# Two layers (attention, Conformer convolution) on eight cores: tap products split differently among the engines, means squared on ScalarE, one group of scale products moved, stores in pairs

### What is the reference?

```python
shift, scale, gate = split(silu_c @ mod_w[i] + mod_b[i], 3)
h = x * (1 + scale) + shift
# i == 0: out = diff_attention(h, hc)   i == 1: out = conformer(h)
x = layer_norm(ALPHA * x + gate * out, ln_g[i], ln_b[i])

def conformer_conv_mixer(h, w_in, dw_w, dw_b, ln_g, ln_b, w_out):
    a, g, z = jnp.split(h @ w_in, 3, axis=-1)
    y = a * jax.nn.sigmoid(g)
    y = depthwise_conv_centered(y, dw_w, dw_b)      # 31 taps for each channel
    y = jax.nn.silu(layer_norm(y, ln_g, ln_b))
    return (y * jax.nn.silu(z)) @ w_out
```

### What does the change do?

`TAPS_DVE` (15, then 2 for each tile) is gone: VectorE makes the first 22 taps of tile 0, GpSimd none of it; in tiles 1 to 7 GpSimd makes the first 17 or 18 taps, VectorE none, and ScalarE the rest (9 in tile 0, then 14, 13, ..., 13, 14; before 7 and then 12). In all three layer norms ScalarE squares the mean out of PSUM, VectorE subtracts the mean out of PSUM from the first pair, and a copy of the mean is made later. The silu of the first four z tiles moves ahead of the second square root. In the last norm the final tiles are divided otherwise, and stored two in one DMA. In the attention's first stage the scale products of tile 7 are put behind the value steps of tile 4 (before: behind the key step of tile 5).

```diff
-            if kt + 2 < KT:
+            if kt + 2 < KT - 1:
                 pe.wait_ge(mod_ready, 2 * kt + 3)
                 scale(kt + 2)
...
             for tile in range(VHALF - 1):
                 value_step(kt, tile, ps[:, value_banks[tile], 0:PAIR])
+            if kt == KT - 4:
+                pe.wait_ge(mod_ready, 2 * KT - 3)
+                scale(KT - 1)
...
-    TAPS_DVE = (15,) + (2,) * (KT - 1)
-    FIRST_ACT = (24,) + (19,) * (KT - 1)
+    FIRST_ACT = (22, 17, 18, 18, 18, 18, 18, 17)
...
-    FIN_ACT, FIN_POOL, FIN_DVE = (0, 1, 2, 4), (3, 5), (6, 7)
-    OUT_ORDER = (0, 1, 3, 2, 6, 5, 7, 4)
+    FIN_ACT, FIN_POOL, FIN_DVE = (0, 1, 2, 3), (4, 5), (6, 7)
+    OUT_PAIRS = (0, 2, 6, 4)
...
+        def wide_product(engine, t):
+            engine.wait_ge(*((mult_done, 1) if t == 0 else (pool_done, t)))
...
+            sp.dma_start(out[:, kt:kt + 2, :], fin[:, kt:kt + 2, :]).then_inc(out_done, 16)
...
+        def mean_square(by_sq, mean, came, squared):
+            act.wait_ge(came, 1)
+            nc.scalar.activation(by_sq, mean, ACT.Square).then_inc(squared, 1)
+        def copy_mean(by, mean, first_centred, copied):
+            act.wait_ge(first_centred, 1)
+            nc.scalar.activation(by, mean, ACT.Copy).then_inc(copied, 1)
...
+        gates(0)
         load_table(1, ACT.Sqrt)
         square(KT - 1)
+        mean_square(own_shift_sq, ps[:, 5, 0:OWN], cshift_ready, cshift_done)
...
+        mean_square(own_shift_sq, ps[:, 5, 0:OWN], fshift_ready, fshift_done)
         act.wait_ge(fvar_done, 1)
         nc.scalar.activation(own_rstd, own_var, ACT.Sqrt, bias=eps[:]).then_inc(fstd_done, 1)
+        copy_mean(own_shift, ps[:, 5, 0:OWN], fcentred, fshift_done)
...
-        for t in range(KT):
+        for t in range(1, KT):
             pool.wait_ge(glu_done, t + 1)
             if t >= 2:
                 pool.wait_ge(conv_done, t - 1)
-            tap_product(nc.gpsimd, t, TAPS_DVE[t], FIRST_ACT[t] - TAPS_DVE[t]).then_inc(pool_done, 1)
+            tap_product(nc.gpsimd, t).then_inc(pool_done, 1)
...
-        def variance(mean, by, by_sq, out_var, mean_sq, shifted, came, came_sq, done):
-            dve.wait_ge(came, 1)
-            nc.vector.tensor_copy(by, mean).then_inc(shifted, 1)
-            dve.wait_ge(shifted, 1)
-            nc.vector.tensor_mul(by_sq, by, by).then_inc(shifted, 1)
-            dve.wait_ge(shifted, 2)
+        def variance(by_sq, out_var, mean_sq, squared, came_sq, done):
+            dve.wait_ge(squared, 1)
             dve.wait_ge(came_sq, 1)
             nc.vector.tensor_sub(out_var, mean_sq, by_sq).then_inc(done, 1)
...
         for ct in range(KT):
-            tap_product(nc.vector, ct, 0, TAPS_DVE[ct]).then_inc(mult_done, 1)
+            if ct == 0:
+                dve.wait_ge(glu_done, 1)
+                tap_product(nc.vector, 0).then_inc(mult_done, 1)
             if ct + 1 < KT:
                 glu(ct + 1)
...
-            dve.wait_ge(mult_done, ct + 1)
             dve.wait_ge(prod_done, act_taps(ct + 1))
-            dve.wait_ge(pool_done, ct + 1)
+            wide_product(dve, ct)
...
-        centre_pair(conv, 0, own_shift, OWN, ccentred)
+        centre_pair(conv, 0, ps[:, 5, 0:OWN], OWN, ccentred)
+        nc.vector.tensor_copy(own_shift, ps[:, 5, 0:OWN]).then_inc(cshift_done, 1)
```

More of the change, by code:

```diff
@@ L1157, in vcol, with tap_product @@
             return vec[:, base + kt:base + kt + 1]
[L1159 to L1164, removed]
+        def tap_product(engine, t):
+            n = FIRST_ACT[t]
+            row = y[:, t % 2, 0:OWN]
+            windows = bass.AP(row.tensor, row.offset, [row.ap[0], [1, OWN], [1, n]])
+            return engine.tensor_mul(prod[:, t % 2, :, 0:n], windows,
+                                     taps[:, t, 0:n].unsqueeze(1).broadcast_to([P, OWN, n]))
+        def wide_product(engine, t):
+            engine.wait_ge(*((mult_done, 1) if t == 0 else (pool_done, t)))
         def final_tile(engine, kt):
@@ L1190, in on_sync @@
             sp.dma_start(unit[:, n % RING, :], io["w_f"][2 * HEADS + u]).then_inc(unit_in[n % RING], 16)
-        for kt in OUT_ORDER:
+        for kt in OUT_PAIRS:
             for done, tiles in ((fin_done, FIN_ACT), (fin_pool, FIN_POOL), (fin_dve, FIN_DVE)):
                 if kt in tiles:
-                    sp.wait_ge(done, tiles.index(kt) + 1)
-            sp.dma_start(out[:, kt, :], fin[:, kt, :]).then_inc(out_done, 16)
-        sp.wait_ge(out_done, 16 * KT)
+                    sp.wait_ge(done, tiles.index(kt) + 2)
+            sp.dma_start(out[:, kt:kt + 2, :], fin[:, kt:kt + 2, :]).then_inc(out_done, 16)
+        sp.wait_ge(out_done, 16 * len(OUT_PAIRS))
     def on_tensor(pe):
@@ L1379, in on_scalar @@
             nc.scalar.activation(sq[:, kt, :], res[:, kt, :], ACT.Square).then_inc(sq_done, 1)
-            for early in ((0, 1), (2, 3), (4, 5), (6, 7))[kt - HALF]:
+            for early in ((0, 1, 2), (3, 4, 5), (6,), (7,))[kt - HALF]:
                 raw_tile(early)
+        mean_square(shift_sq[:], ps[:, 3, 0:WIN], shift_ready, shift_done)
         act.wait_ge(set_done, 2)
@@ L1384, in on_scalar @@
         nc.scalar.activation(rstd[:], var[:], ACT.Sqrt, bias=eps[:]).then_inc(std_done, 1)
+        copy_mean(shift[:], ps[:, 3, 0:WIN], centred, shift_done)
         load_table(0, ACT.Sigmoid)
@@ L1441, in on_scalar @@
         for kt in range(KT):
-            if kt in (0, HALF):
-                gates(kt // HALF)
+            if kt == HALF:
+                gates(1)
             act.wait_ge(cscaled, PIECE_OF[kt] + 1)
@@ L1475, in sum_squares, with centre_half @@
                 nc.gpsimd.tensor_add(total, total, x[:, kt, :]).then_inc(summed, 1)
-        def centre_half(x, by, n, root, done):
+        def centre_half(x, by, n, copied, root, done):
+            pool.wait_ge(copied, 2)
             pool.wait_ge(root, 1)
@@ L1488, in on_gpsimd @@
         sum_squares(sq, WIN, sq_done, sq_summed)
-        centre_half(res, shift[:], WIN, std_done, centred_pool)
+        centre_half(res, shift[:], WIN, shift_done, std_done, centred_pool)
         pool.wait_ge(const_in, 32)
@@ L1506, in on_gpsimd @@
                                     cols[:, ABIAS, kt:kt + 1], ALU.mult, ALU.add).then_inc(x1_done, 1)
-        centre_half(conv, own_shift, OWN, cstd_done, ccentred_pool)
+        centre_half(conv, own_shift, OWN, cshift_done, cstd_done, ccentred_pool)
         for kt in range(1, KT, 2):
@@ L1512, in on_gpsimd @@
         sum_squares(csq, OWN, fsq_done, fsq_summed)
-        centre_half(last_row, own_shift, OWN, fstd_done, fcentred_pool)
+        centre_half(last_row, own_shift, OWN, fshift_done, fstd_done, fcentred_pool)
         for kt in FIN_POOL:
@@ L1594, in on_vector @@
                 accumulate(dev_sum[:], dev_sum[:], res[:, ot, :], dev_summed)
-        variance(ps[:, 3, 0:WIN], shift[:], shift_sq[:], var[:], ps[:, 6, 0:WIN], shift_done, shift_ready, var_ready,
-                 var_done)
+        variance(shift_sq[:], var[:], ps[:, 6, 0:WIN], shift_done, var_ready, var_done)
         dve.wait_ge(sq_done, 1)
         dve.wait_ge(pivoted, 2)
-        centre_pair(res, 0, shift[:], WIN, centred)
+        centre_pair(res, 0, ps[:, 3, 0:WIN], WIN, centred)
         dve.wait_ge(std_done, 1)
@@ L1605, in on_vector @@
         spread(res, 1, rstd[:], WIN, scaled)
+        dve.wait_ge(shift_done, 2)
         centre_pair(res, 1, shift[:], WIN, centred)
@@ L1637, in glu @@
                 dve.wait_ge(prod_done, act_taps(ct - 1))
-                dve.wait_ge(mult_done, ct - 1)
-                dve.wait_ge(pool_done, ct - 1)
+                wide_product(dve, ct - 2)
             nc.vector.tensor_mul(y[:, ct % 2, :], value_psum(ct), sig[:, ct % 2, :]).then_inc(glu_done, 1)
@@ L1645, in on_vector @@
         for ct in range(KT):
-            dve.wait_ge(glu_done, ct + 1)
-            if ct >= 2:
-                dve.wait_ge(conv_done, ct - 1)
-            tap_product(nc.vector, ct, 0, TAPS_DVE[ct]).then_inc(mult_done, 1)
+            if ct == 0:
+                dve.wait_ge(glu_done, 1)
+                tap_product(nc.vector, 0).then_inc(mult_done, 1)
             if ct + 1 < KT:
@@ L1658, in on_vector @@
                 terms = MEAN_SLOT + 1
-            dve.wait_ge(mult_done, ct + 1)
             dve.wait_ge(prod_done, act_taps(ct + 1))
-            dve.wait_ge(pool_done, ct + 1)
+            wide_product(dve, ct)
             nc.vector.tensor_reduce(conv[:, ct, :], prod[:, ct % 2, :, 0:terms], AX.X, ALU.add).then_inc(conv_done, 1)
             if ct == HALF:
+                dve.wait_ge(conv_done, HALF)
                 dve.wait_ge(chalf_ready, 1)
                 off_pivot(conv, slice(0, HALF), ps[:, 6, 0:OWN], OWN, cpivoted, PIVOT)
-        variance(ps[:, 5, 0:OWN], own_shift, own_shift_sq, own_var, ps[:, 7, 0:OWN], cshift_done, cshift_ready, cvar_ready,
-                 cvar_done)
+        variance(own_shift_sq, own_var, ps[:, 7, 0:OWN], cshift_done, cvar_ready, cvar_done)
         dve.wait_ge(csq_done, 1)
```

(10 more changed lines are left out.)

### What did one profiled run look like?

How to read it: one execution, slowest core, us unless ns; L and a number is a source line. 1 busy time by engine, 2 the same in 40 slices (tenths; PEclk the granted TensorE clock), 3 DMA queues, 4 the chain that set the end, 5 groups by cost and what they waited for, 6 DMA issues and landing times. The chain is left out here.

```text
span 482.8 us, 7901 instructions; the slowest of 8 cores (478.0 to 482.8 us)
## 1 busy us (share of the span) xinstructions
PE 456.4 (95%) x3148; PEld 418.2 (87%) x3148; DVE 333.6 (69%) x480; ACT 240.5 (50%) x424; POOL 131.1 (27%) x100
## 2 busy tenths in 40 slices
PE   6599999999999999999999999999999999998792
PEld 2598889889789889989988988998998999998792
DVE  1656667479879578597677858855758357999844
ACT  2634564337635425544454562552357238688532
POOL 0310421010520111151111133111102226998522
PEclk9999999999999999999999999999999999999897
DMA  7999971135194020348120039302009485875301
GB/s 196 327 333 342 287 255 44 45 130 175 48 305 172 1 87 1 126 152 291 45 87 2 1 130 302 135 1 88 1 3 327 174 301 198 254 240 190 126 1 43
DMA packets 20920, 72.04 MB, mean 149 GB/s; under 512 B 2706, under 2 KB 4114, under 8 KB 20756
## 3 DMA queue, kind: packets, MB, share of 16 engines
q1 hardware_dynamic: 20884, 71.54, 44.3%
HBM read 71.01 MB, written 0.52 MB: 148 GB/s over the span
## 5 line engine op out<-in xcount | busy, mean ns | idle before, releaser
L353 PE MATMUL keep_ps<-at_wv_hi,at_h_hi 128*128 128x256 f32 x320 | 92.0, 288 | 0.0
L353 PE MATMUL keep_ps<-at_wv_lo,at_h_hi 128*128 128x256 f32 x320 | 90.4, 282 | 0.0
L353 PE MATMUL keep_ps<-at_wv_hi,at_h_lo 128*128 128x256 f32 x320 | 90.4, 282 | 0.0
L863 DVE TENSOR_REDUCE at_peak<-keep_ps 79x1 f32<-79x1280 f32 x32 | 47.4, 1485 | 52.5 <-PE keep_ps L393 52.5
L662 ACT ACTIVATE at_prob<-keep_ps,at_peak 79x1280 f32<-79x1280 f32 x32 | 42.4, 1326 | 79.0 <-DVE at_peak L863 43.5
L353 PEld LDWEIGHTS keep_ps<-at_wv_hi,at_h_lo 128*128 128x128 f32 x320 | 61.6, 193 | 0.0
L353 PEld LDWEIGHTS keep_ps<-at_wv_hi,at_h_hi 128*128 128x128 f32 x320 | 60.9, 190 | 0.3
L353 PEld LDWEIGHTS keep_ps<-at_wv_lo,at_h_hi 128*128 128x128 f32 x320 | 60.7, 190 | 0.0
L795 POOL TENSOR_SCALAR at_prob<-at_prob,at_weight 79x1280 f32<-79x1280 f32 x16 | 21.3, 1334 | 142.3 <-DVE at_weight L872 142.0
L344 PE MATMUL keep_ps<-at_h_hi,at_wk_hi 128*128 128x512 f32 (+1 forms) x192 | 49.9, 369 | 6.9 <-issue 4.5
L344 PE MATMUL keep_ps<-at_h_lo,at_wk_hi 128*128 128x512 f32 (+1 forms) x192 | 48.7, 363 | 0.0
(11 more groups left out here) (199 smaller groups left out, 846.1 us busy)
## 6 DMA issues: line engine op xcount, KB each, us to landing
cf_unit<-in_w_f SPq DMA_DIRECT2D x40, 512.0 KB, 4.8
at_unit<-in_mod_t SPq DMA_DIRECT2D x32, 512.0 KB, 6.9
at_unit<-in_w_f SPq DMA_DIRECT2D x16, 512.0 KB, 4.2
sx_x<-in_x_t SPq DMA_DIRECT2D x8, 640.0 KB, 15.7
at_kv_raw<-in_w_k SPq DMA_DIRECT2D x8, 512.0 KB, 8.4
at_kv_raw<-in_w_v SPq DMA_DIRECT2D x8, 512.0 KB, 4.2
at_unit<-in_w_scale SPq DMA_DIRECT2D x6, 512.0 KB, 16.1
at_unit<-in_w_shift SPq DMA_DIRECT2D x4, 512.0 KB, 16.0
```

What stands on the lines that cost most here:

```text
L353: last = nc.tensor.matmul(out, h[:, kt, tok], w[:, kt // 4, cols], start=(kt == 0 and part == 0), stop=(kt == KT - 1 and part == 2))
L863: nc.vector.tensor_reduce(peak[0:QROWS, s:s + 1], score_banks(g, s), AX.X, ALU.max, negate=True).then_inc(peak_done, 1)
```

### How fast was the old version?

| what | value |
|---|---|
| time, median of 3 runs | 485.36 us (lowest 482.35) |
| time of the profiled execution | 484.88 us |
| its span on the slowest core | 482.8 us (cores 478.0 to 482.8) |
| PE busy | 456.4 us, 95% |
| DVE busy | 333.6 us, 69% |
| ACT busy | 240.5 us, 50% |
| POOL busy | 131.1 us, 27% |
| granted TensorE clock, mean | 0.989 to 0.990 on every core |
| VectorE tap reductions (L1662) | 8, mean 4.341 us |
| GpSimd tap products (L1163) | 8, mean 4.637 us |
| GpSimd's final tiles (L1167) | 2, mean 0.686 us |
| stores of the output | 8 of 64 KB, 1.6 us from issue to landing |

### What was expected?

TensorE, 95% busy, bounds the kernel, so only its idle time at the convolution can be won there. Gains of 3.0 + 0.2 + 0.9 + 0.3 = 4.4 us take 485.4 to 481.0 us, range 477.5 to 484.5.

### Faster or slower?

The edit saved 1.4% of the run time.

The changed kernel takes 477.15 us (median of 4 runs, 476.90 to 477.92) against 484.84 us for the kernel before (median of 4; 484.32 of the three compared): the ratio is 0.9856, 95% interval 0.9838 to 0.9874. On the 485.36 us of the table that ratio gives 478.4 us. The cores' spans in the profiled executions are 478.0 to 482.8 us before (mean 481.2) and 471.9 to 475.3 us after (mean 473.9).

The account below looks back on a forecast made before the run.

Parts of the forecast that it names:

- The two-tap product waits for GpSimd, and GpSimd's next product for it: Convolution: VectorE's tap product takes 0.88 us, ends 0.28 us behind GpSimd's, as if waiting; then the gate product, pitch about 5.2.
- The pitch becomes 4.95 us, with GpSimd back to back: Convolution: GpSimd's 18 taps cost 4.90 us, pitch about 4.95; ScalarE's 13 taps just under; six pitches win 1.9 us.
- The first reduction starts 1.3 us earlier: Convolution, first tile: 22 taps on VectorE at about 3.2 us; GpSimd no longer has nine taps behind VectorE's product.
- The last reduction ends 3.0 us earlier, all of it out of TensorE's idle time: End of convolution: last reduction about 3.0 us earlier, won from TensorE's 4.5 us of waits for VectorE's reductions.
- The moved scale products: 0.3 us, one wait of 0.46 filled: Scale products issued at another place may fill one TensorE wait of about 0.46 us, for a gain of 0.3 us.
- The end: 0.9 us from the stores: Kernel's end: eight stores issued in series over 4.07 us; four leave sooner, though GpSimd finishes tile 5 later: 0.9 us.
- The copy of the mean leaves the chain: 0.2 us: Kernel's end: the copy of the mean (0.29) leaves the chain, a hop to ScalarE comes in: 0.2 us.
- The other way, 486 us: Convolution: gate product waits for GpSimd or longer shares slow each other; pitch 5.4 us, last store waits for GpSimd: 486 us.

Follow-up runs that it names:

- the old end: Changed kernel with final tiles 0, 1, 2, 4 on ScalarE, 3 and 5 on GpSimd, and eight one-tile stores, as before; 478.77 us in a single execution.

### Why was the prediction right, and what it sized too small?

The forecast was 481.0 us, within 477.5 to 484.5, no change beyond 2% and 4.4 us of gain. Measured were 1.4% (7.0 us by the ratio, 7.2 by the medians of the compared executions). The direction and the class were right. By the ratio the time is 478.4 us, 0.9 inside the range; the median of 477.15 us lies 0.35 us under its lower end. So the range held only just, and the sum was too small.

The main cause of the measured outcome is the new division of the taps: with it alone the kernel before took 480.59 us instead of 484.65, and without it the changed kernel took 480.28 instead of 477.15. It gives 3.1 to 4.1 of about 7 us. It takes away VectorE's two-tap product, which stood until GpSimd's running product had ended and held up GpSimd's next one: the pitch of the reductions fell from 5.22 to 4.96 us.

- *The two-tap product waits for GpSimd, and GpSimd's next product for it.* Right. An extra product of 128 x 128 on VectorE with both operands in SBUF took 0.97 us and ended 0.14 us behind GpSimd's product, and all 48 such products, 0.36 to 0.99 us long, ended 0.13 to 0.16 us behind it; with one operand read from PSUM instead it took 0.28 us, and the kernel's pitch was 4.97 us instead of 5.27. The Trainium skill's page "SBUF — State Buffer", sections "SBUF: two separate sides" and "Who interferes with whom", states it: the port pair that VectorE and GpSimd share is "an exclusive lock, not a bandwidth split", and a VectorE instruction with two SBUF inputs contends with a GpSimd instruction that reads SBUF. The traces agree with both: GpSimd's product kept its 4.86 us, and the operand in PSUM took the wait away.
- *The pitch becomes 4.95 us, with GpSimd back to back.* Right: 4.96 us in the mean, 5.22 before. It is not even: 4.98, 4.80, 5.27, 4.77, 5.16, 5.15, 4.62. The longest one comes from ScalarE, which stood 0.48 us for the gated row and 0.95 us for TensorE's gate product, so that the fourth reduction began 0.76 us late; before, with one tap less on ScalarE, the fourth reduction began without a wait. So ScalarE's share isn't just under GpSimd's, as forecast: VectorE waited for ScalarE ahead of three reductions (0.46, 0.76 and 0.25 us) and for GpSimd ahead of three (0.28, 0.52 and 0.20). The fifth has the pivot's 0.68 us on VectorE in front of the gate product, and with this GpSimd starts its next product 0.5 us late, which makes the sixth long.
- *The first reduction starts 1.3 us earlier.* Mis-sized by 0.3: 1.6 us, from 12.76 to 11.13 us behind the raw products. VectorE's 22 taps took 3.09 us where I had scaled 3.2 us. The stated reason, GpSimd's nine taps behind VectorE's product, fits this row of the kernel before (core 5):

```profile
406.40 4.56 POOL L1163 TENSOR_TENSOR cf_prod<-cf_y,cf_taps 128x1152 f32<-128x1152 f32 x1 [0.59 <-DVE cf_y L1629]
```

  Nine taps, 1152 elements, took GpSimd as long as 17 taps (4.63 us); VectorE's 15-tap product, both operands in SBUF, had begun at 406.26 and ran 2.16 us. By the times GpSimd waited here for VectorE; no run tries it by itself.
- *The last reduction ends 3.0 us earlier, all of it out of TensorE's idle time.* Mis-sized: 3.45 us (1.6 at the first tile and 1.8 from the pitch of seven tiles; the forecast's own parts, 1.9 and 1.3, add up to 3.2 and not 3.0). The first output product starts 3.7 us earlier; the other 0.3 us come with TensorE's clock, which behind the last reduction stayed full on three cores and before on none. TensorE's listed waits shrank by only 2.8 us (4.5 to 1.7). A listed wait is counted from the modelled end of the matmuls before it, and in a stream without waits the next ones start before that end (eight matmuls from 434.69 end at 435.75, and the next start at 435.58); so the waits understate what can be won, and the idle time was no upper bound.
- *The moved scale products: 0.3 us, one wait of 0.46 filled.* This is the step that failed by most. With the products put back the stretch from the fifth key step to the first query product is 20.52 us, with them moved 18.82: 1.7 us. Two waits went (0.46 and 0.57 on one core), not one: the earlier scale products give TensorE something to do while tile 5's low part is made, and by the time that they and that key step are through, tile 6's is there too. Those 1.0 us count for more by the same rule as above: from the start of the value steps to that of TensorE's next piece of work it was 2.07 and 2.22 us with the waits, and 1.46 and 1.37 without (means of eight cores), 1.45 us in all; the rest lies in smaller gaps from the key step of tile 6 on. The price was read off the wait row instead of off the starts on both sides of it. The kernel's time shows less of this gain: with the products back it was 0.9 us longer, and not clear of noise.
- *The end: 0.9 us from the stores.* Right in mechanism (with eight stores the issues took 4.07 us in a row, with four 2.31) and small in size: 1.2 us in the traces, 1.4 in the issues less 0.2 in the landing.
- *The copy of the mean leaves the chain: 0.2 us.* It won next to nothing. With the old division of the final tiles and eight stores kept, the first store comes 3.08 us behind TensorE's last product, and 3.11 us before the change. The variance starts 0.24 us sooner (0.10 us behind the end of TensorE's last sum, before 0.34), but GpSimd's subtraction now waits for ScalarE's copy of the mean and starts at 468.82, 0.25 us behind the reciprocal's start, where before it started 0.05 us behind it; VectorE's two scalings, with both operands in SBUF, then take 0.87 us instead of 0.67. That these stand for GpSimd is argued from the times, not tried by itself. In the other two norms the traces show no gain either: with the new norms and the old taps it is 12.68 us from the raw products to the first reduction (before 12.76), and 5.72 us from the last reduction to the first output product (before 5.74).
- *The other way, 486 us,* had two conditions: that the gate product too waits for GpSimd, and that the longer shares slow each other. Neither came. The gate product reads one operand from PSUM and took 0.31 us with GpSimd in the middle of a product. GpSimd's 18 taps took 4.85 to 4.99 us, forecast 4.90, and ScalarE's seven taps in a row 2.26 us where six had taken 1.97, so that neither was slowed by more than 0.1 us.

By trace, the taps give 3.7 us (with the stretch behind them, and the 0.3 us of clock in it), the scale products 1.7 and the stores 1.2: 6.6 of the 7.3 us between the mean spans. The rest is the start to the first key step, 22.5 us before and 21.8 after. In the six executions of the experiments its mean lay between 21.2 and 22.6 us; nothing in the change acts there, so the rest is luck.

### What carries over to other kernels?

Look for VectorE operations with both operands in SBUF that start while GpSimd reads SBUF: here such an operation cost the rest of GpSimd's instruction, and what stands behind it on VectorE, possibly GpSimd's own next input, was delayed with it. Reading one operand from PSUM took the wait away. Moving a small piece of work to the engine that already has the most of it was right here, since it shortened GpSimd's stand between two products (0.6 us before, 0 to 0.5 after) and cost GpSimd 0.2 us. Price a wait by the starts of the instructions on both sides of it, with and without it, and not by the idle time listed.

### What did the runs show of the hardware?

TensorE's clock fell after one short wait, in some cores and not in others. In the changed kernel TensorE waits 1.7 us for the last reduction on every core. On three cores (2, 3 and 6) the clock stays at full speed and the first output product follows the last reduction's end by 4.65 us; on the five others it follows by 5.92 us. The two cases, as stretches of 3 us that begin about 0.3 us behind the last reduction on core 2 and on core 4 (us; then busy time and count of PE, PEld, DVE, ACT and POOL; PEclk; DMA share; GB/s):

```profile
443.60:446.60 3.00, 3.00 (x28) 2.96 (x28) 2.32 (x6) 2.17 (x5) 1.27 (x1) 1.00 0.33 132
```

```profile
446.00:449.00 3.00, 3.00 (x19) 2.96 (x19) 2.30 (x6) 2.18 (x5) 1.27 (x1) 0.64 0.37 141
```

A mean granted clock of 0.64 in these 3 us means that most of them ran at the lower of the two levels, 1.2 GHz. The Trainium skill, page "TensorE: Matmul & The Clock Gate", part 1, says that the gate knows only half rate and full rate. The trace agrees: in steps of 0.8 us the granted clock of core 4 is 0.50 from 447.2 to 449.6 us, and 1.00 up to 446.4 and from 450.4 on. The faster cores then wait 0.2 us for gated tiles, and take 16.37 us instead of 16.12 for the output products and last sums, so that the lower clock costs about 1.0 us (1.27 less 0.25).

The same place in the other traces: where the last wait was 1.7 to 1.9 us, the clock stayed full behind it on 24 of 40 cores (the changed kernel, the new taps alone, the extra product out of PSUM, the scale products back, the old end); where it was 2.4 to 2.7 us, on 4 of 24, and in the kernel before on none of its eight. So a shorter wait went with fewer falls; unless that is chance, a small part of the gain from the taps (0.3 us) is of this kind. What decided between cores of one kernel, after the same wait and the same work, stays open.
